# One layer with product-key retrieval on eight cores: dots of the u rows moved from VectorE to TensorE, the second half of the u tiles gathered without repeats, and all u tiles gathered ahead of the v tiles

## The edit

VectorE's products with the spread tokens are gone. TensorE turns each u tile, 16 blocks of 128 x 128, through two PSUM banks; ScalarE and VectorE copy the turned rows back over the tile; TensorE then multiplies them by all 32 tokens, and a small matmul adds the four quarters. A dot therefore exists for every token and every fetched row, and a u tile of the second half is gathered by the owner's list too, without repeats. Ownership goes to the first tile of a half and to the first half, where it was the last. The gate shares go to the owner's place by themselves, over slots 5 to 15, and are multiplied by the activated dots in `mix`. The order of the gathers becomes 32 u tiles, then 32 v tiles; a v tile is used only from step 32 on.

```diff
-LAG = 17
...
+LAG = TILES
 PACED = 15
 HOMES = 17
 IN_FLIGHT = 4
 GROUP = 4
...
-BLOCKS = [(0, 4), (4, 16), (16, TILES)]
+BLOCKS = [(PAIRS, PAIRS + GROUP), (PAIRS + GROUP, TILES), (0, PAIRS)]
+LOOKS = [4, 5, 6, 7, 0, 1, 2, 3]
+LOOK_SLOTS = len(LOOKS) // 2
+SHARE_SLOT = LOOK_SLOTS + 1
+MIX_SLOT = SHARE_SLOT + 11
+EARLY = MIX_SLOT - 2
+TURN_BANKS = [4, 5]
+DOT_BANKS = [6, 7]
...
+def block_of(tile):
+    return [a <= tile < b for a, b in BLOCKS].index(True)
+def shared_in(slot):
+    first = 3 * (slot - SHARE_SLOT)
+    return [n if slot >= SHARE_SLOT and n < TILES else None for n in range(first, first + 3)]
+def looked_in(slot):
+    return [2 * slot, 2 * slot + 1, None] if slot < LOOK_SLOTS else [None] * 3
+def act_keeps(q):
+    return q // 4 < LOOK_SLOTS or q % 2 == 0
+def mixes(n):
+    return 1 if n < EARLY else n - EARLY + 2
...
+        def kept(q):
+            return S["act_kept" if act_keeps(q) else "dve_kept"], sum(act_keeps(m) == act_keeps(q) for m in range(q + 1))
+        def turn_bank(q):
+            return bank[TURN_BANKS[q % len(TURN_BANKS)]]
+        def dot_bank(n):
+            return DOT_BANKS[n % len(DOT_BANKS)]
...
-                ns, base = slice(half * PAIRS, (half + 1) * PAIRS), CODE0 + half * CODE_HALF
-                G.iota(own_code[:, ns], [[CODE_STEP, PAIRS]], base=base, channel_multiplier=1, allow_small_or_imprecise_dtypes=True)
-                ins = G.iota(tile_code[:, ns], [[CODE_STEP >> 7, PAIRS]], base=base >> 7, channel_multiplier=0, allow_small_or_imprecise_dtypes=True)
+                ns, base = slice(half * PAIRS, (half + 1) * PAIRS), CODE0 + (PAIRS - 1) * CODE_STEP + half * CODE_HALF
+                G.iota(own_code[:, ns], [[-CODE_STEP, PAIRS]], base=base, channel_multiplier=1, allow_small_or_imprecise_dtypes=True)
...
-                if what == "u":
-                    pool.wait_ge(S["idx_ready"], half + 1)
+                if what == "u" and half == 0:
+                    pool.wait_ge(S["idx_ready"], 1)
                 else:
-                    pool.wait_ge(S["idx_v_ready"], 1 + [a <= tile < b for a, b in BLOCKS].index(True))
+                    pool.wait_ge(S["idx_own_ready"], 1 + block_of(tile))
...
-                elif what == "v":
-                    G.indirect_dma_start(home(G0 + g), None, d["peer_v"], bass.IndirectOffsetOnAxis(idx_v[:, tile:tile + 1], 0),
+                elif what == "v" or half:
+                    G.indirect_dma_start(home(G0 + g), None, d["peer_v" if what == "v" else "peer_u"], bass.IndirectOffsetOnAxis(idx_own[:, tile:tile + 1], 0),
...
+            def keep_turned_rows(n, c):
+                q = 4 * n + c
+                if n < TILES and act_keeps(q):
+                    act.wait_ge(S["u_turned"], q + 1)
+                    A(home(USE_OF["u", n])[:, c * QC:(c + 1) * QC], turn_bank(q), ACT.Copy).then_inc(S["act_kept"], 1)
+            def share_gates(n):
+                if n is None:
+                    return
+                if n == 0:
+                    act.wait_ge(S["token_gates_set"], HALVES)
+                    act.wait_ge(S["tiles_hot"], len(BLOCKS))
                 if n >= 2:
                     act.wait_ge(S["shares_mm"], n - 1)
+                many = PAIRS if n < PAIRS else TILES
                 for a in range(2):
-                    ins = A(shares[:, n % 2, n:TILES, a], hot_tile[:, n, n:TILES], ACT.Copy, scale=coef[:, n % 2, a:a + 1])
+                    ins = A(shares[:, n % 2, 0:many, a], hot_tile[:, n, 0:many], ACT.Copy, scale=token_gates[:, n, a:a + 1])
                 ins.then_inc(S["shares_ready"], 1)
+            def keep_dots(n):
+                act.wait_ge(S["u_dots"], n + 1)
+                if n >= 2:
+                    act.wait_ge(S["dots_mm"], n - 1)
+                A(token_dots[:, n % 2, :], bank[dot_bank(n)][:, 0:P], ACT.Copy, scale=rr[:, S_X2]).then_inc(S["dots_out"], 1)
+            def activate(n):
+                act.wait_ge(S["dots_mm"], n + 1)
+                A(dot_acts[:, n, :], bank[dot_bank(n)][:, P:P + T], ACT.Gelu_apprx_tanh).then_inc(S["acts"], 1)
+            for slot in range(TILES + 2):
+                first, second, third = shared_in(slot)
+                share_gates(first)
+                keep_turned_rows(slot, 0)
+                share_gates(second)
+                keep_turned_rows(slot, 1)
+                if slot >= 2:
+                    activate(slot - 2)
+                share_gates(third)
+                keep_turned_rows(slot, 2)
+                keep_turned_rows(slot, 3)
+                if 1 <= slot <= TILES:
+                    keep_dots(slot - 1)
...
-            def row_dots(n):
-                use = USE_OF["u", n]
-                dve.wait_ge(*landed(use))
-                for a in range(2):
-                    dve.wait_ge(S["xb_ready"], 2 * n + a + 1)
-                    cs = slice(a * D // 2, (a + 1) * D // 2)
-                    V.tensor_tensor_reduce(home(use)[:, cs], home(use)[:, cs], psum[:, 4 + 2 * a:6 + 2 * a, :].rearrange("p b n -> p (b n)"),
-                                           1.0, 0.0, ALU.mult, ALU.add, dot[:, a, n:n + 1]).then_inc(S[("first_dots", "dots")[a]], 1)
-                dve.wait_ge(S["first_dots"], n + 1)
-                dve.wait_ge(S["dots"], n + 1)
...
+            def mix(a, b):
+                dve.wait_ge(S["acts"], b)
+                shared = bank[SHARE_BANKS[a // PAIRS]][:, a % PAIRS * T:(a % PAIRS + b - a) * T].rearrange("p (n t) -> p n t", t=T)
+                V.tensor_tensor(coefs[:, a:b, :], dot_acts[:, a:b, :], shared, ALU.mult).then_inc(S["coef_ready"], 1)
+            keep_gates(1)
             dve.wait_ge(S["table_out"], HALVES)
-            V.copy_predicated(table, table1.bitcast(mybir.dt.uint16), table1).then_inc(S["table_ready"], 1)
-            look(0)
-            place_block(0)
-            keep_gates(1)
-            dve.wait_ge(S["coefs_set"], 1)
-            for n in range(1, TILES):
-                row_dots(n)
-                if n >= 2:
-                    collect(n - 2)
-                if n in LATE_LOOKS:
-                    look(LATE_LOOKS[n])
-                if n == GROUP:
-                    place_block(1)
-                if n == max(LATE_LOOKS):
-                    place_block(2)
-                mark_places(n - 1)
-            mark_places(TILES - 1)
-            collect(TILES - 2)
-            collect(TILES - 1)
+            V.copy_predicated(table1, table.bitcast(mybir.dt.uint16), table).then_inc(S["table_ready"], 1)
+            for slot in range(TILES + 2):
+                first, second, third = shared_in(slot)
+                early, late, _ = looked_in(slot)
+                mark_places(first)
+                keep_turned_rows(slot, 1)
+                mark_places(second)
+                mark_places(third)
+                if early is not None:
+                    look(early)
+                keep_turned_rows(slot, 3)
+                if late is not None:
+                    look(late)
+                if slot in (0, 1, LOOK_SLOTS - 1):
+                    place_block((0, 1, LOOK_SLOTS - 1).index(slot))
+                if slot == MIX_SLOT:
+                    dve.wait_ge(S["shares_mm"], TILES)
+                    mix(0, EARLY)
+                elif slot > MIX_SLOT:
+                    mix(slot - 3, slot - 2)
+            mix(TILES - 1, TILES)
...
-            def spread_tokens(n):
-                if n == 0:
-                    pe.wait_ge(S["pick_row_set"], 1)
-                    pe.wait_ge(S["x_rows_set"], 1)
-                for a in range(2):
-                    if n:
-                        pe.wait_ge(S[("first_dots", "dots")[a]], n)
-                    for j in (2 * a, 2 * a + 1):
-                        ins = MM(bank[4 + j], pick_row[0:PARTS * T, n % PAIRS].rearrange("p a n -> p (a n)"), x_rows[0:PARTS * T, QC * j:QC * (j + 1)], start=True, stop=True)
-                    ins.then_inc(S["xb_ready"], 1)
...
+            def turn_rows(n, c):
+                if n >= TILES:
+                    return
+                use, q = USE_OF["u", n], 4 * n + c
+                if c == 0:
+                    pe.wait_ge(*landed(use))
+                if q >= len(TURN_BANKS):
+                    pe.wait_ge(*kept(q - len(TURN_BANKS)))
+                for j in range(QUADS):
+                    k = QUADS * c + j
+                    ins = turn(turn_bank(q)[:, j * P:(j + 1) * P], home(use)[:, k * P:(k + 1) * P], ident)
+                ins.then_inc(S["u_turned"], 1)
+            def dot_rows(n, c):
+                if not 0 <= n < TILES:
+                    return
+                rows = home(USE_OF["u", n])
+                if c == 0 and n >= len(DOT_BANKS):
+                    pe.wait_ge(S["acts"], n - len(DOT_BANKS) + 1)
+                pe.wait_ge(*kept(4 * n + c))
+                for j in range(QUADS):
+                    k = QUADS * c + j
```

(149 more changed lines are left out.)

26 lines of the change are left out of this document (5 added, 21 removed).

## What the kernel has to compute

```python
def peer_ffn(x, w_q, subkeys, u_tab, v_tab):          # 8 heads, 128 x 128 experts, top 16
    ...
        top_s, top_pos = lax.top_k(cand, PEER_TOPK)
        experts = jnp.take_along_axis(cand_id, top_pos, axis=-1)
        g = jax.nn.softmax(top_s, axis=-1).astype(xblk.dtype)
        u = u_tab[experts]                             # rows of 2048 float32, 8 KB
        a = jax.nn.gelu(jnp.einsum('thkd,td->thk', u, xblk))
        vv = v_tab[experts]
        return jnp.einsum('thk,thkd->td', g * a, vv)

def reference(x, ...):
        h = rmsnorm(x, norm_mix_g[l])
        ...                                            # gMLP and attention from h @ w_in
        x = x + jnp.concatenate([out_a, out_b], axis=-1) @ w_out[l]
        x = x + peer_ffn(rmsnorm(x, norm_ffn_g[l]), peer_w_q[l], peer_subkeys[l], peer_u[l], peer_v[l])
```

## Where the time went without the edit

| | us |
|---|---|
| median of 3 runs | 401.18 (400.16 to 402.87) |
| profiled execution, its own time | 400.87 |
| its span, slowest core | 399.0 |
| PE busy | 291.4 (73%) |
| VectorE busy | 185.5 (46%) |
| ScalarE busy | 72.5 (18%) |
| GpSimd busy | 75.8 (19%) |

### Its profile

The page is one execution under the profiler, slowest core; times in us unless marked ns, Lnnn a source line. Parts: engine busy times, 40 slices in busy tenths (PEclk is TensorE's granted clock), DMA queues, the critical chain, the costliest instruction groups (busy, mean ns, idle before and its releaser), DMA issues. The chain is left out here.

```text
span 399.0 us, 4540 instructions; the slowest of 8 cores (396.3 to 399.0 us)
## 1 busy us (share of the span) xinstructions
PE 291.4 (73%) x1657; PEld 112.1 (28%) x1657; DVE 185.5 (46%) x521; ACT 72.5 (18%) x197; POOL 75.8 (19%) x94
## 2 busy tenths in 40 slices
PE   1899779999997934648663476788878857575666
PEld 0345436346332201213222322323222212110002
DVE  1560035440004102373868889999989944500001
ACT  1400313222003000002003242334124322200000
POOL 2000020000004000000232227233137633240000
PEclk9999969998999876755686555555559975565556
DMA  7999999999999999999999999999999999999993
GB/s 220 316 334 325 334 333 330 338 331 330 336 332 335 347 334 333 338 345 331 328 344 322 333 342 339 335 338 333 324 334 330 332 335 339 333 338 328 337 313 129
DMA packets 15886, 129.76 MB, mean 325 GB/s; under 512 B 2364, under 2 KB 3004, under 8 KB 4032
## 3 DMA queue, kind: packets, MB, share of 16 engines
q1 hardware_dynamic: 6048, 65.93, 49.7%
q0 software_dynamic: 9520, 63.38, 47.3%
q10 hardware_dynamic: 296, 0.16, 0.2%
HBM read 132.93 MB, written 0.26 MB: 334 GB/s over the span
## 5 line engine op out<-in xcount | busy, mean ns | idle before, releaser
L796 DVE CUSTOM_DVE_ANT_0 ring<-ring,psum 128x1024 f32<-128x1024 f32 x56 | 66.0, 1216 | 18.9 <-DMA ring<-in_peer_u,idx 17.5
L1144 PE MATMUL psum<-xt,ht 96*128 96x512 bf16 x128 | 57.4, 553 | 17.9 <-DVE dot L796 16.1
L1215 PE MATMUL psum<-ring,ht 128*32 128x512 f32 x200 | 42.3, 931 | 18.1 <-DMA ring<-in_peer_v,idx_v 18.1
L422 POOL DMA_INDIRECT ring<-in_peer_u,idx x28 | 26.7, 953 | 117.8 <-DVE idx L819 70.9
L882 PE MATMUL psum<-ring,xt 128*32 128x256 f32 x256 | 25.3, 556 | 18.2 <-DMA ring<-in_w_pq 18.2
L1036 PE MATMUL psum<-ring,ht 128*128 128x512 f32 x64 | 32.9, 638 | 0.0
L419 POOL DMA_INDIRECT ring<-in_peer_v,idx_v x25 | 24.9, 995 | 26.3 <-DVE dot L796 14.8
L1144 PEld LDWEIGHTS psum<-xt,ht 96*128 96x128 bf16 x128 | 9.1, 111 | 61.7 <-DVE dot L796 55.5
L882 PE MATMUL psum<-ring,mixt 128*32 128x512 f32 x128 | 19.6, 752 | 8.1 <-DMA ring<-in_w_out 8.1
L914 PE MATMUL psum<-ring,ht 128*128 128x320 f32 x64 | 23.8, 499 | 0.0
L534 ACT ACTIVATE dot_act<-dot 128x1 f32<-128x1 f32 x32 | 9.4, 294 | 69.0 <-DVE dot L796 69.0
(11 more groups left out here) (253 smaller groups left out, 335.4 us busy)
## 6 DMA issues: line engine op xcount, KB each, us to landing
ring<-in_w_z SPq DMA_DIRECT2D x8, 2048.0 KB, 29.1
ring<-in_w_out SPq DMA_DIRECT2D x8, 2048.0 KB, 19.7
ring<-in_w_pq SPq DMA_DIRECT2D x7, 2048.0 KB, 41.9
ring<-in_w_lat SPq DMA_DIRECT2D x4, 1664.0 KB, 22.6
ring<-in_w_uq SPq DMA_DIRECT2D x4, 768.0 KB, 34.6
xt<-in_xt SPq DMA_DIRECT2D x2, 1024.0 KB, 11.2
ring<-in_w_ukv SPq DMA_DIRECT2D x2, 1024.0 KB, 37.8
ring<-in_w_pq SPq DMA_DIRECT2D x2, 1024.0 KB, 39.8
```

Of the source, the lines that this page charges most:

```text
L422: G.indirect_dma_start(home(G0 + g), None, d["peer_u"], bass.IndirectOffsetOnAxis(idx[:, half, pair:pair + 1], 0)).then_inc(rows_in[g % HO ...
L796: V.tensor_tensor_reduce(home(use)[:, cs], home(use)[:, cs], psum[:, 4 + 2 * a:6 + 2 * a, :].rearrange("p b n -> p (b n)"), 1.0, 0.0, ALU. ...
L1144: ins = MM(bank[4 + j], pick_row[0:PARTS * T, n % PAIRS].rearrange("p a n -> p (a n)"), x_rows[0:PARTS * T, QC * j:QC * (j + 1)], start=Tr ...
L1215: ins = MM(psum[T * j:T * (j + 1), 2, :], coefs[:, n, :], w[:, :, j, :], start=n == 0, stop=n == TILES - 3)
```

## A guess before measuring

The kernel was taken as bound by its transfers. From 228 us, 33 steps of 3.25 us plus 10 us end u work near 345 us, then 42, 4 and 2 us: 393, said 396 us, 8 in 10 within 389 to 416.

## Timing with the edit

Change in run time: +11.2%.

The changed kernel takes 447.46 us (median of 4 runs, 444.17 to 451.79) against 401.3 us. So counted it is 446.2 us for the changed kernel, a ratio of 1.112, 95% interval 1.1035 to 1.1205: slower by 45 us.

The account below looks back on a forecast made before the run.

Parts of the forecast that it names:

- The saved bytes: In the gathers of the second half of u: some 340 repeated rows skipped, 2.8 MB, 8.3 us.
- That VectorE and ScalarE fit: Per u tile, VectorE swaps two 1216 ns products for two PSUM copies of about 0.7 us; ScalarE gains as many; fits.
- The step of 3.25 us: TensorE per u tile: 2.1 us of transposes plus 1.1 us of matmuls, 3.2 us, counted as 33 steps of 3.25 us.
- The gate shares: In eleven steps of the u work: about 1 us each, largely through ScalarE, 10 us in all.
- The first steps: Start of TensorE's u work: steps begin near 228 us, each taking 3.25 us like all 33.
- The rest from there: After the u work: 15 v tiles to send, 42 us, 4 us of last matmuls, 2 us between span and time.
- The other side, 415 us: Slower case: transposes at clock near 0.7, 3.9 us a tile, u work ends near 367 us; slower over 1%: 0.32.

## Afterwards

### Why the prediction was wrong

**Main cause.** The change moved the u dots from VectorE, where they hid under the transfers, to TensorE, where they do not. A u tile costs TensorE 3.99 us at full clock without gate shares and 5.41 to 6.09 us with them, while its rows arrive in 2.6 to 3.1 us (an estimate: 128 rows of 8 KB, in the second half some 17% fewer, at 336 GB/s). With 17 homes the gathers then wait for TensorE (95.6 us in 26 waits on one core), the transfers drop from 334 to 136 to 237 GB/s, and the u tiles end at 381 to 397 us on the eight cores. Shown by leaving out: without the turns, the copies and three quarters of the multiplications, all else kept, the kernel took 395.4 us instead of 446.2, with transfers at 334 GB/s. That it is TensorE's own work and not the wait for the copies is read from the trace: in the 3.99 us step no turn waits for a copy.

**The forecast.** It said 396 us, within 389 to 416, by four steps: 8 us of transfers saved; 3.25 us a step of TensorE; 10 us for gate shares, so an end of the u work near 345 us; 48 us from there to the end.

- *The saved bytes.* In keeping with the runs: 8.3 us expected, and 6 us won with TensorE out of the way (395.4 against 401.4 us).
- *That VectorE and ScalarE fit.* Right in the steps without gate shares: one copy is 0.69 us and no line of the 3.99 us step waits.
- *The step of 3.25 us.* This failed. The turns were priced well (0.54 us for four, 0.58 found). The multiplications were not: 32 records of the trace 0.07 us apart were read as 32 matmuls, but a float32 multiplication leaves two records, so it was 16 matmuls, 0.14 us apart on average. Nor does that spacing carry over, as those hold on to one quarter of the array four times in a row and the new ones go round the four quarters. In the changed kernel the first records of a group of four start within 0.02 us, the second ones 0.13 us after the first, and the next turn 0.22 us after those: 0.36 us a group and 1.44 us a tile instead of the 1.1 us in the sum. A group of two took 0.35 us at the same clock, so the price is one of the group and not of the matmul. That the sum was not further off is luck: read rightly, the old row would have given 2.2 us a tile. The Trainium skill, page "TensorE: Matmul & The Clock Gate", section "Part 3: Packing small matmuls — row/col tiling", states that matmuls in different column tiles run at the same time; the trace agrees, with starts within 0.02 us. The adding matmul (some 0.24 us) and about 0.04 us at each change from turns to multiplications were left out. Together 0.7 us a step; over the last 17 steps 65.5 us instead of 55 us on core 5.
- *The gate shares.* This failed too. The eleven steps with them were to take 46 us; they took 62.9 us, and the same on a second core that kept its clock. The longer step explains 8 us of that, the shares 9 us: they cost 19 us over the eleven steps (62.9 against 43.9 us), not 10. TensorE waits 0.71 us in each of the eleven for VectorE's one-hot rows, which stand behind a copy in its queue, and three more matmuls, later six, stand in the step. With the shares of 30 of 32 tiles left out the eleven steps took 45.3 us and the kernel 425.1 us, 21 us less.
- *The first steps.* Five steps from 228 us were put at 3.25 us. On core 5 the sixth step began adding at 255.5 us, 11 us later than that count. The work starts near 231 us, look-ups of the owners stand in steps 0 to 3 with waits for VectorE, and in some cores VectorE or ScalarE stand for 2 to 3.5 us near 245 us, for a cause that the trace does not name. That pause stays open.
- *The rest from there.* The 48 us after the u work, 46 of them within the span, came out a little short: 50 to 54 us on every core of the changed kernel, and of the kernels with part of the dots or of the shares left out. 15 v tiles were counted; on core 6 the transfers from 380 us to the end carried 306 GB/s x 52 us, 15.9 MB, or 17 tiles of 0.93 MB (an estimate). So the rule was nearly sound and its input wrong: added to core 5's 383.8 us the 53 us give its span of 437.1 us, and those 383.8 us are 39 us beyond the 345 (11 + 17 + 10, the three terms above, with rounding).
- *The slowest core.* Core 0 was at a granted clock of 0.63 from 303 to 335 us and needed 27.4 us for three steps in which core 6, at full clock, needed 17.8; it ended at 446.9 us. The forecast made nothing of cores that differ.
- *The other side, 415 us.* It named the right chain (TensorE late, homes late, transfers starved) and the wrong reason, a low clock. On core 6 the clock was 1.00 from 258 to 380 us; there is simply too much work. That its 3.9 us a tile is near the 3.99 us found is luck.

**The order.** With v tiles between the u tiles again the kernel took 428.9 us: all u tiles first costs 17 us of the 45, because 15 v tiles and more still have to be sent after the last u tile. It costs nothing to speak of where TensorE keeps up: the kernel of 395.4 us has that same order and transfers at 334 GB/s throughout. The two parts are not additive causes: the late TensorE is needed for both.

**What leaving out work can hide.** With half of the turns and multiplications left out the kernel took 461.4 us, 15 us more, since TensorE was then granted half clock (0.50 from 258 to 345 us on the slowest core), with a step of 5.20 us there and 3.07 us at full clock; with half of the multiplications left out it took 447.4 us, unchanged, partly for the clock (0.76 from 268 to 345 us on one core) and partly because turns began to wait for copies. Neither disproves the main cause, as the time still followed the end of the u tiles by 51 to 54 us, but neither could be read without the clock.

### What to carry to other kernels

Before work moves from an engine that hides under the transfers to another, price one full step of the new engine with all that stands in it (helper matmuls, waits for rows made elsewhere, the first steps) and compare it with the transfer of one tile; above it, every buffer only delays the stall. Count instructions in the code, not records in the trace, and take the price from a row of the same form: here two quarter-wide multiplications side by side cost as much as four. When part of the work is left out to test a bound, look at the granted clock first, as a lighter load can be slower.

### What the runs showed of the hardware

- *Less work, lower clock.* In the kernel with half the turns and multiplications left out TensorE's records fill 25.00 of 26 us at a clock of 0.53, and a step of 5.20 us became 3.07 us when the clock went to 1.00. The full step, 16 turns and 16 quarter-wide multiplications, held 1.00 for 64 us on core 6. The Trainium skill, page "TensorE: Matmul & The Clock Gate", section "What's actually happening", states that half rate is the default and activity releases it; the runs bear it out in part, as the kernel with the whole work was granted 1.00 and the one with half of it 0.53, though its records filled nearly all of the time.
- *Turns and the clock.* The Trainium skill, page "TensorE: Matmul & The Clock Gate", section "Part 4: PE-mode transpose", states that the full clock does not engage for transposes. A stretch of 63.73 busy us in 64, more than half of it turns (0.58 us for four, beside 0.36 us for four multiplications), was granted 1.00 here, with 272 ns a turn; the measurement decides, for this mixture. No run had turns alone.
- *Side by side.* Four quarter-wide float32 multiplications, one for each quarter of the array, start within 0.02 us and cost 0.36 us with the change back to turns; two of them cost 0.35 us. Four in a row on one quarter came to 0.14 us each in the kernel before, although two quarters overlapped there.
